# Softmax division applied to the gate's rows instead of to the probabilities

### What does this kernel compute?

```python
proj = x @ w_in + b_in            # qa, ka, va, ga, qb, kb, vb, gb, qi, ki, wi
# group A: 9-chunk key band, relative-position bias; group B: top-256 keys of an indexer
pr = softmax(s, axis=-1)          # exp(s - max) / total, per query and head
o = einsum('bhqk,bnkhd->bnqhd', pr, v)
y = concatenate([ya * silu(ga), yb * silu(gb)], -1) @ w_out
return layer_norm(ALPHA * x + y + sigmoid(x @ w_pg + b_pg) * (p @ w_ple))
```

### What was edited?

The probabilities stay undivided. The gate is kept as rows (query by channel) and no longer turned as a block; once a head's reciprocal is there, VectorE multiplies that head's 128 gate columns by it. TensorE turns these 128 columns into PSUM at the start of the head's product with the values. ScalarE copies one half of that product, VectorE adds the other half and multiplies by the turned gate in PSUM.

```diff
-B_STAGES = {"scores": 0, "least": 1, "exp": 2, "norm": 3, "pv": 10, ...}
+B_STAGES = {"scores": 0, "least": 1, "exp": 2, "norm": 3, "scale": 8, "pv": 10, ...}
 # TensorE
                 elif what == "turn":
-                    pe.wait_ge(norm_ok, h + 1)
+                    pe.wait_ge(exp_ok, h + 1)
...
                 elif what == "pv":
+                    pe.wait_ge(scaled, h + 1)
                     if h:
                         pe.wait_ge(y_ok, h)
+                    nc.tensor.transpose(pv_ps[:, 2 * P:3 * P], gate_rows[:, bass.ts(h % H_A, P)], ident[:])
 # ScalarE
+                elif what == "pv_sum":
+                    act.wait_ge(pv_ok, h + 1)
+                    if h > H_A:
+                        act.wait_ge(yb_lo, h - H_A)
+                    elif h:
+                        act.wait_ge(y_ok, h)
+                    nc.scalar.copy(pv_sum[:], pv_ps[:, P:2 * P]).then_inc(half_ok, 1)
 # VectorE
             def norm(h):
                 dve.wait_ge(exp_ok, h + 1)
-                ch.link(nc.vector.reciprocal(inv[:], total[:]))
-                w = tiles_of(h) * P
-                nc.vector.tensor_scalar(prob_of(h)[:, 0:w], prob_of(h)[:, 0:w], inv[:], None, ALU.mult).then_inc(norm_ok, 1)
+                if h:
+                    dve.wait_ge(scaled, h)
+                nc.vector.reciprocal(inv[:], total[:]).then_inc(norm_ok, 1)
+
+            def scale(h):
+                dve.wait_ge(norm_ok, h + 1)
+                dve.wait_ge(gated, GATES.index(g_block(h)) + 1)
+                at = bass.ts(h % H_A, P)
+                nc.vector.tensor_scalar(gate_rows[:, at], gate_rows[:, at], inv[:], None, ALU.mult).then_inc(scaled, 1)
 
             def pv(h):
-                dve.wait_ge(pv_ok, h + 1)
-                ch.link(nc.vector.tensor_copy(pv_sum[:], pv_ps[:, P:2 * P]))
+                dve.wait_ge(half_ok, h + 1)
                 ch.link(nc.vector.tensor_tensor(pv_sum[:], pv_ps[:, 0:P], pv_sum[:], ALU.add))
-                dve.wait_ge(turn_read, turn_no("block_turn", g_block(h)) + 1)
-                at = bass.ts(h % H_A, P)
-                y = pv_sum[:] if h >= H_A else y_f[:, at]
-                nc.vector.tensor_tensor(y, pv_sum[:], gate_t[:, at], ALU.mult).then_inc(y_ok, 1)
+                y = pv_sum[:] if h >= H_A else y_f[:, bass.ts(h, P)]
+                nc.vector.tensor_tensor(y, pv_ps[:, 2 * P:3 * P], pv_sum[:], ALU.mult).then_inc(y_ok, 1)
...
-                        nc.vector.tensor_tensor(g1[:], g1[:], g2[:], ALU.mult).then_inc(gated, 1)
+                        nc.vector.tensor_tensor(gate_rows[:, bass.ts(number(b), COL)], g1[:], g2[:], ALU.mult).then_inc(gated, 1)
...
-                        nc.vector.tensor_copy(gate_t[:, bass.ts(number(b), COL)], t_ps).then_inc(turn_read, 1)
```

More of the change, by code:

```diff
@@ L124 @@
 B_PERIOD = 55, 8
-B_STAGES = {"scores": 0, "least": 1, "exp": 2, "norm": 3, "pv": 10, "pv_sum": 11, "y_hi": 13, "y_lo": 14}
+B_STAGES = {"scores": 0, "least": 1, "exp": 2, "norm": 3, "scale": 8, "pv": 10, "pv_sum": 11, "y_hi": 13, "y_lo": 14}
 B_TURNS = 6, 8
@@ L158, in make_schedule @@
             first, late = (k1 + 4, 0) if n == 0 else (start[b] + 1, 1)
-            stages += [(first, ("scores", n)), (first + 1, ("least", n)), (first + 2, ("exp", n)), (first + 3, ("norm", n)),
+            stages += [(first, ("scores", n)), (first + 1, ("least", n)), (first + 2, ("exp", n)), (first + 3, ("norm", n)), (first + 3, ("scale", n)),
                        (first + 4 + late, ("turn", n, 0)), (first + 5 + late, ("turn", n, 1))]
@@ L169, in make_schedule @@
                 stages += [(end[b] + 1, ("sigmoid", b)), (end[f"PLE{n}"] + 2, ("gate", b))]
-            if what[0] in "QG":
-                stages.append((end["V7"] + 3 if b == "QB0" else end[b] + (7 if b[0] == "G" else 5 if b == "QB1" else 4), ("block_turn", b)))
+            if what[0] == "Q":
+                stages.append((end["V7"] + 3 if b == "QB0" else end[b] + (5 if b == "QB1" else 4), ("block_turn", b)))
     heavy = [start[b] + i for b in BLOCKS if kind(b) in "KV" and number(b) >= 2 for i in range(8)]
@@ L203 @@
 TURNS = [s for s in SCHEDULE if s[0] in TURN_STAGES]
-SPLIT_TURNS = [s for s in TURNS if s[0] in ("ki_turn", "kb_turn", "v_turn", "turn") or (s[0] == "block_turn" and s[1][0] == "Q")]
 HEADS = [s[1] for s in ORDER_OF["scores"]]
@@ L212, in turn_no @@
     return TURNS.index(stage)
-def split_no(*stage):
-    return SPLIT_TURNS.index(stage)
 def pool_splits(n):
@@ L310, in build_program @@
     v_t = prob[:, 0:BAND]
-    gate_t = sb("gate_t", [P, SEQ])
+    gate_rows = sb("gate_rows", [P, SEQ])
     by_tile = lambda ap, c: ap[:, 0:KEY_TILES * c].rearrange("p (t c) -> p t c", c=c)
@@ L367, in build_program @@
     turned, turn_hi, turn_read = sem("turned"), sem("turn_hi"), sem("turn_read")
-    s_ok, band_ok, low_ok, exp_ok, norm_ok, pv_ok, y_ok = (
-        sem("s_ok"), sem("band_ok"), sem("low_ok"), sem("exp_ok"), sem("norm_ok"), sem("pv_ok"), sem("y_ok"))
+    s_ok, band_ok, low_ok, exp_ok, norm_ok, scaled, half_ok, pv_ok, y_ok = (
+        sem("s_ok"), sem("band_ok"), sem("low_ok"), sem("exp_ok"), sem("norm_ok"), sem("scaled"), sem("half_ok"), sem("pv_ok"), sem("y_ok"))
     b_hi, b_lo, yb_hi, yb_lo = sem("b_hi"), sem("b_lo"), sem("yb_hi"), sem("yb_lo")
@@ L718, in _ @@
                     b = step[1]
[L719 to L722, removed]
+                    pe.wait_ge(row_ready, [e for e in EVACS if e[0] == "Q"].index(b) + 1)
                     turn_tiles(step, [(t_tiles[:, t, :], g1[:, bass.ts(t, P)], ident[:]) for t in range(4)])
@@ L889, in _ @@
                     turned_hi(step, [(pt[:, tiles[0]:tiles[-1] + 1, 0, :], t_tiles[:, 0:len(tiles), :])])
+                elif what == "pv_sum":
+                    h = step[1]
+                    act.wait_ge(pv_ok, h + 1)
[4 more added lines that the diff above has]
+                    nc.scalar.copy(pv_sum[:], pv_ps[:, P:2 * P]).then_inc(half_ok, 1)
                 elif what == "b_split":
@@ L931, in turned_lo @@
             def turned_lo(step, parts):
-                dve.wait_ge(turn_hi, SPLIT_TURNS.index(step) + 1)
+                dve.wait_ge(turn_hi, TURNS.index(step) + 1)
                 for dst, src, h in parts:
@@ L971, in ki_rope @@
                 k = kw[:, :, 0:D_IDX].rearrange("p t (a c) -> p t a c", a=2)
-                ch.link(rotate(nc.vector, ch, k, halves(gate_t[:, 0:KEY_TILES * D_IDX], half), tab[:, 0, :, 0:half], tab[:, 1, :, 0:half]))
+                ch.link(rotate(nc.vector, ch, k, halves(gate_rows[:, 0:KEY_TILES * D_IDX], half), tab[:, 0, :, 0:half], tab[:, 1, :, 0:half]))
                 nc.vector.tensor_copy(ki_twice, kw[:, :, 0:D_IDX].unsqueeze(2).broadcast_to([P, KEY_TILES, 2, D_IDX])).then_inc(ki_roped, 1)
@@ L982, in g1_free @@
                         return
-                    if s[0] == "gate" and kind(s[1]) == "PG":
+                    if s[0] == "gate":
                         dve.wait_ge(gated, GATES.index(s[1]) + 1)
@@ L1072, in _ @@
                     sin, cos = (tab[:, i, :, D_IDX // 2:FREQS] for i in range(2))
-                    rotate(nc.vector, ch, halves(kb, HEAD_DIM // 2), halves(gate_t[:], HEAD_DIM // 2), sin, cos).then_inc(kb_roped, 1)
+                    rotate(nc.vector, ch, halves(kb, HEAD_DIM // 2), halves(gate_rows[:], HEAD_DIM // 2), sin, cos).then_inc(kb_roped, 1)
                 elif what == "ki_turn":
@@ L1122, in _ @@
                     else:
-                        nc.vector.tensor_tensor(g1[:], g1[:], g2[:], ALU.mult).then_inc(gated, 1)
+                        if kind(b) == "GB":
+                            dve.wait_ge(y_ok, GROUP * (number(b) + 1))
+                        else:
+                            dve.wait_ge(kb_roped, 1)
+                        nc.vector.tensor_tensor(gate_rows[:, bass.ts(number(b), COL)], g1[:], g2[:], ALU.mult).then_inc(gated, 1)
                 elif what == "block_turn":
@@ L1177, in _ @@
                     norm(step[1])
+                elif what == "scale":
+                    scale(step[1])
                 elif what == "pv_sum":
```

### What does the profiler show before the change?

The page is one execution under the profiler, slowest core; times in us unless marked ns, Lnnn a source line. Parts: engine busy times, 40 slices in busy tenths (PEclk is TensorE's granted clock), DMA queues, the critical chain, the costliest instruction groups (busy, mean ns, idle before and its releaser), DMA issues.

```text
span 619.6 us, 8488 instructions; the slowest of 8 cores (611.1 to 619.6 us)
## 1 busy us (share of the span) xinstructions
PE 579.5 (94%) x3292; PEld 529.1 (85%) x3292; DVE 437.7 (71%) x606; ACT 292.2 (47%) x392; POOL 191.5 (31%) x115
## 2 busy tenths in 40 slices
PE   6999899899999999999999999998888999998992
PEld 5989899678999989999899899997666888887781
DVE  3676652884545767858769765648987888877885
ACT  4555123576422253342452522216774778675650
POOL 2000702356333083172261393311143211123111
PEclk9999899999999999999999999999877888888887
DMA  8657683888213084294393463226886889898752
GB/s 202 195 190 260 186 211 102 269 274 271 69 35 112 34 237 163 68 227 140 121 237 115 146 207 112 77 86 182 255 259 186 187 232 295 203 314 270 265 154 68
DMA packets 32440, 111.74 MB, mean 180 GB/s; under 512 B 3872, under 2 KB 6064, under 8 KB 32016
## 3 DMA queue, kind: packets, MB, share of 16 engines
q1 hardware_dynamic: 30096, 102.32, 52.4%
q0 software_dynamic: 2304, 8.88, 8.2%
HBM read 110.13 MB, written 1.05 MB: 179 GB/s over the span
## 4 chain that ended last, share of the span: by engine, by line
PE 65%; DVE 15%; DMA 10%; ACT 6%; issue 4%; POOL 0%; SPq 0%; ACTq 0%; DVEq 0%
PE banks L617 59%; DMA raw<-in_w_slabs 6%; DVE slab_lo L928 5%; PE banks L701 3%; ACT slab_hi L792 3%; DMA raw<-in_x_t 3%; PE banks L772 2%; DVE x_lo L928 1%; DMA bias_row<-in_b_rows 1%; DVE prob_t L934 1%; ACT x_hi L792 1%; DVE pv_sum L1049 1%; PE banks L773 1%; ACT y_prob L880 1%; PE banks L743 1%
## 5 line engine op out<-in xcount | busy, mean ns | idle before, releaser
L578 POOL TENSOR_TENSOR slab_lo<-raw,slab_hi 128x1024 fp32r<-128x1024 f32 x59 | 146.2, 2485 | 342.6 <-ACT slab_hi L792 342.3
L792 ACT CAST slab_hi<-raw 128x1024 fp32r<-128x1024 f32 (+2 forms) x168 | 156.2, 946 | 93.3 <-DMA raw<-in_w_slabs 40.4
L928 DVE TENSOR_TENSOR slab_lo<-raw,slab_hi 128x1024 fp32r<-128x1024 f32 (+2 forms) x109 | 127.5, 1179 | 44.2 <-ACT slab_hi L792 31.5
L617 PE MATMUL banks<-x_hi,slab_hi 128*128 128x384 f32 (+1 forms) x512 | 121.8, 314 | 1.8 <-DVE masks_band L962 1.8
L617 PE MATMUL banks<-x_hi,slab_lo 128*128 128x384 f32 (+1 forms) x512 | 119.8, 310 | 0.0
L617 PE MATMUL banks<-x_lo,slab_hi 128*128 128x384 f32 (+1 forms) x512 | 119.8, 310 | 0.0
L617 PE MATMUL banks<-slab_hi,x_hi 128*128 128x512 f32 (+1 forms) x286 | 113.1, 395 | 4.4 <-POOL slab_lo L578 1.5
L617 PE MATMUL banks<-slab_hi,x_lo 128*128 128x512 f32 (+1 forms) x286 | 109.4, 383 | 0.0
L617 PE MATMUL banks<-slab_lo,x_hi 128*128 128x512 f32 (+1 forms) x286 | 109.1, 381 | 0.0
L617 PEld LDWEIGHTS banks<-x_hi,slab_hi 128*128 128x128 f32 x512 | 80.3, 189 | 2.9 <-issue 2.1
L617 PEld LDWEIGHTS banks<-x_hi,slab_lo 128*128 128x128 f32 x512 | 79.8, 189 | 0.0
(11 more groups left out here) (183 smaller groups left out, 731.0 us busy)
## 6 DMA issues: line engine op xcount, KB each, us to landing
raw<-in_w_slabs SPq DMA_DIRECT2D x172, 512.0 KB, 5.3
raw<-in_x_t SPq DMA_DIRECT2D x15, 512.0 KB, 5.4
bias_row<-in_b_rows POOLq DMA_DIRECT2D x13, 256.0 KB, 7.1
raw<-in_w_first SPq DMA_DIRECT2D x16, 164.0 KB, 4.0
row<-in_x_own POOLq DMA_DIRECT2D x1, 1024.0 KB, 12.3
toeplitz<-in_toep POOLq DMA_DIRECT2D x8, 128.0 KB, 4.3
kv_b<-in_ln_g POOLq DMA_DIRECT2D x1, 1024.0 KB, 9.6
masks_band<-in_ln_b POOLq DMA_DIRECT2D x1, 1024.0 KB, 13.3
```

The lines of the kernel that those rows point to most:

```text
L578: nc.gpsimd.tensor_tensor(l, raw[:, done % RAW, at], f(h), ALU.subtract).then_inc(pool_lo_ok, 1)
L617: last = nc.tensor.matmul(o, ll if p == 2 else lh, rl if p == 1 else rh, start=first and p == 0 and opens, stop=final and p == 2 and closes)
L792: last = nc.scalar.copy(h, raw[:, n % RAW, at])
L928: last = nc.vector.tensor_tensor(l, raw[:, n % RAW, at], f(h), ALU.subtract)
```

### How fast was the old version?

| | before |
|---|---|
| median of 3 runs | 625.41 us (624.35 to 661.26) |
| profiled execution | 621.37 us, span 619.6 us |
| TensorE busy | 579.5 us (94%) |
| VectorE busy | 437.7 us (71%) |
| ScalarE busy | 292.2 us (47%) |
| GpSimd busy | 191.5 us (31%) |
| chain that ended last | PE 65%, DVE 15%, DMA 10%, ACT 6%, issue 4% |
| busy tenths of PE in 40 slices | 6999899899999999999999999998888999998992 |
| granted clock of PE in 40 slices | 9999899999999999999999999999877888888887 |

### What was expected?

TensorE's roughly 13 us idle after 425 us bounded the gain; 2.1 us of wait, about 1 of slow matmuls and 2.2 at the last product made 5, ScalarE's loss and VectorE's gain 1 each: 625.4 to about 620.5 us, range 613 to 627.

### Faster or slower?

Faster: a run takes 1.4% less time than it did.

The changed kernel took 615.38 us (median of 4, 614.37 to 618.13) against 624.88 us before: ratio 0.9862, 95% interval 0.9826 to 0.9897, which is 8.6 us less.

What follows compares the result with a forecast made beforehand.

Steps and rivals of the forecast that it cites:

- the turn's wait for the division: On the path among the sparse heads after 425 us: TensorE's turn no longer waits for the division, 2.1 us gained.
- 1 us of slow matmuls: On TensorE's path right after the turn's wait for the division: about 1 us of slow matmuls saved.
- The last head's product falls from 2.48 to about 0.3 us: Last head's product with the gate, straight ahead of the closing 18.89 us of matmuls: 2.2 us less on the path.
- VectorE loses some 10 us, most of it hidden: VectorE over the eight sparse heads: multiplications, PSUM copies and gate copies removed, scalings added; some 10 us less work, mostly hidden.
- The band heads: Eight band heads, TensorE busy 99% of the time: nothing to gain, VectorE's savings there are off the path.
- the 0.2 to 0.8 us estimated: The eight added 128x128 scalings on VectorE, for the sparse heads: estimated at 0.2 to 0.8 us.
- ScalarE's new waits give 1 us back: ScalarE, taking over eight copies, must wait for the product: perhaps 1 us of the gain lost.
- the strongest way to a slower kernel: Eight late ScalarE copies waiting for TensorE hold weight-slab splits and transfers; at 1 us each beyond savings, about 628 us.
- About 13 us of idle TensorE bound the gain: TensorE's idle time between 425 us and the end product's start at 589 us, about 13 us, caps the gain.

### Why the prediction held its range and missed the main cause

The forecast was 620.5 us, between 613 and 627, from 625.4; measured were 615.4 us, ratio 0.9862. Direction and range held; the gain was 8.6 us where 5 were summed. That it came this near is in part luck: the largest term of the sum, 3.1 us for the turn's wait for the division, gave 1.1 us, and gains that the sum did not have took its place.

**The main cause.** It is the new path of the gate to the product, not the division. With the division put back on the probabilities and the rest of the change kept, the kernel took 614.49 us beside 614.05 for the changed one and 623.61 for the kernel before on the same chip: a ratio of 0.9863 where the changed kernel had 0.9840, so about 8.5 us of the gain stayed. Two parts of that path were priced by themselves in the kernel before. Moving one gate block's turn from between the two turns of the first sparse head's probabilities to behind them gave 0.9959. Letting the last multiplication read one factor from PSUM gave 0.9962. Together, if they add, these are about 5 of the 8.5 us (0.41% and 0.38% of 623 us). The other 3 or 4 us were not separated; what else lies in that path are the copy moved to ScalarE, the gate copies of VectorE and the other block turns that fall away. A lighter VectorE as such may be a part of it: with the multiplication of the probabilities left out of the kernel before, 6.3 us of VectorE's work, its time over the eight sparse heads fell from 109.7 to 106.3 us.

**"The turn's wait for the division, 2.1 us, and 1 us of slow matmuls": this step failed.** It took a wait of TensorE for its worth. With the division left out of the kernel before, the time from V7 (the last band head's V evacuation) to the first sparse head's product shortened by 1.3 us in the mean of the cores (50.7 to 49.4), and with the division put back in the changed kernel it was 1.1 us longer (45.9 to 47.0). TensorE went on sooner and then waited at the next stop. The schedule's turns share one PSUM bank, and the gate block's turn came next in it; VectorE freed the bank for it only behind a gate multiplication of 2.83 us. What the forecast missed is that gate turn. It blocked the second turn of the probabilities and the matmuls behind it; on core 4 ScalarE's two evacuations of that head lay 8.20 us apart before (6.8 to 8.9 over the cores) and 5.47 with the gate's turn moved, and in the changed kernel they lie 5.4 to 5.5 us apart on every core. The waits themselves did not shrink: before, the one for the division (2.65 us on core 4) and the one at the gate's turn (4.31 us) came to 4.6 to 7.0 us over the cores, and in the changed kernel TensorE waits 5.8 to 6.0 us at one stroke on every core, 2.83 us of it for VectorE's gate multiplication, which still stands ahead of the split that frees the bank. That multiplication takes 0.68 us for the second gate block; here it starts 0.46 us behind a GpSimd subtraction of 2.74 us (core 4 before). What it would be worth to part the two was not tested.

The division did cost time at another place, as work on VectorE. In the mean of the cores ScalarE's two evacuations lay 7.6 us apart before and 5.5 in the changed kernel, and from the second one to the product with the gate it was 11.5 and 8.9 us; these 2.2 and 2.6 us are the whole gain of 4.9 us up to the product. The second part was 9.5 us in the kernel before without the division, whose evacuations stayed 7.9 us apart, and 10.4 us in the changed kernel with the division put back. There VectorE, in its order, still multiplied the next head's probabilities (1.04 us on core 4) and split slabs before it came to the product that TensorE had long finished. The 1 us of slow matmuls was read from core 3; on core 4 the matmuls behind the wait of 2.65 us were not slow (0.23 us apart).

**"The last head's product falls from 2.48 to about 0.3 us": right.** It measured 0.29 us in all 16 heads of all cores, and the stretch behind it, up to the last row of the layer norm, shortened from 30.4 to 28.6 us (from 29.9 without the two cores of lower clock), which is 1.3 to 1.8 us where 2.2 were summed; the kernel before with only that multiplication's factor in PSUM had 28.5. The trace shows where the long time came from: the long one starts 0.06 us behind a GpSimd subtraction and ends 0.14 us behind it. The Trainium skill, "SBUF — State Buffer", section "Who interferes with whom", says that a VectorE instruction with two SBUF inputs contends with a GpSimd instruction that reads SBUF, and one with at most one SBUF input outside the two-port modes does not; this trace agrees (2.47 us against 0.29 us). Whether the same saving also counts inside the sparse heads is not shown: with the factor alone moved, the time over them was 108.6 us after 109.7, and two profiles of one kernel differ by 1.4 us there.

**"VectorE loses some 10 us, most of it hidden": right.** Between 425 us and the closing matmuls, the multiplications of the probabilities, the last multiplications, the copies and the gate copies were 6.3 + 8.5 + 2.5 + 1.4 us on core 3, and the scalings and last multiplications that stand for them are 4.1 + 2.3 us on core 6: 12.3 us less, while the time over the sparse heads fell by 2.0 to 2.5 us in the mean of the cores. The band heads, with TensorE busy 99% of the time, gained nothing, as forecast: V7 came at 421.5 us after 420.6. The scalings, with a mean of 0.52 us, lay inside the 0.2 to 0.8 us estimated.

**"ScalarE's new waits give 1 us back": not seen.** Its nine copies behind 425 us took 2.4 us on core 6 with no wait ahead of them, and on the other cores it sat idle ahead of them for 1.0 us in all at most; the strongest way to a slower kernel, transfers held by these copies, was not seen either.

**"About 13 us of idle TensorE bound the gain": held, but read from an untypical core.** The page was that of a core with a mean clock of 0.940, whose matmuls were long and whose idle time was therefore short. Six of the eight cores had 0.981 to 0.986; core 0, with TensorE busy 63.87 of the 75 us behind 425 and 80.77 of the 90 behind 500, had 20 us idle up to 590 us. The bound should have been taken from several cores.

### What carries over to other kernels?

A wait on the profile is worth what the next stop leaves of it (here 1.1 to 1.3 us of a wait of 2.1 to 3.0 us): follow the engine to where it would stand next, above all where several steps share one PSUM bank, before its length goes into the sum. When a change does several things, look at the side effects (a turn that leaves a shared bank, an operand that moves from SBUF to PSUM) with the same care as at its headline. Where the times of one small VectorE operation range from 0.3 to 2.5 us, look for what runs on GpSimd at the long ones; here reading one operand from PSUM ended them.

### What did the runs show of the hardware?

The same 128x128 multiplication took 0.29 to 2.48 us with both factors in SBUF, and 0.29 us throughout with one in PSUM, in the changed kernel and in the one-line edit alike. The scaling by a column that replaced the division ran from SBUF to SBUF and kept such outliers, 0.27 us at the least and 2.20 us at the most on core 6. And a wait of TensorE could cost more than its length: the matmuls of 512 columns behind a wait of 4.31 us started 0.43 us apart, at a granted clock of 0.50 (1.2 GHz) between 459.5 and 461.5 us, and from 462.51 us on they were 0.23 us apart again, at 1.00 (2.4 GHz). The length of the wait alone did not tell: behind 2.65 us on this core they stayed 0.23 us apart, and behind 2.10 us on core 3 five matmuls were 0.43 us apart before they went on at 0.26. The rows behind the longer wait (kernel before, core 4):

```profile
458.40 0.63 PE L701 MATMUL banks<-ident,block_row 128*128 128x128 f32 x4 [4.31 <-DVE prob_t L934]
...
460.38 0.63 PE L617 MATMUL banks<-slab_lo,x_hi 128*128 128x512 f32 x1
460.81 0.63 PE L617 MATMUL banks<-slab_hi,x_lo 128*128 128x512 f32 x1
...
462.51 0.39 PE L617 MATMUL banks<-slab_lo,x_hi 128*128 128x512 f32 x1
462.74 0.39 PE L617 MATMUL banks<-slab_hi,x_lo 128*128 128x512 f32 x1
```
